# Second layer's attention of a two-block model: q/k norms and rope placed behind the input units, memory units placed in halves inside the softmax

## The chip, the core and the metric

One core of a Trainium2 chip runs the whole program. The metric is device time in microseconds (us), the median over runs. Engines: PE (matmul), DVE (VectorE), ACT (ScalarE), POOL (GpSimd) and SP, which here issues nearly all DMAs. Each engine works through its own queue in order; semaphores join them.

## The reference

A first block of two layers (a state-space mixer, then differential attention, each with a feed-forward part) and a second block of two layers with a memory attention. Sequence 256, width 1024, float32. What matters here is the differential attention of layer 1, and the keys and values of the memory (for both layers of the second block), which are computed in the same stage:

```python
proj = xn @ in_w                                  # 1024 -> 3072: q, k, v
q = apply_partial_rope(rmsnorm(q, q_norm_g), cos, sin)   # norm over heads of 64
k = apply_partial_rope(rmsnorm(k, k_norm_g), cos, sin)
for blk in range(2):                              # 128 queries each
    p = softmax(mask(q . k * scale))              # two maps for each of 8 heads
    attn = p[:, :, 0] - lam * p[:, :, 1]
    outs.append(attn @ v)
o = rmsnorm(o, subln_g) * (1.0 - lambda_init)
x = x + o @ out_w
...
mem_n = rmsnorm_2(mem, mem_norm)
mkv = mem_n @ mem_w_kv[l]                         # l = 0, 1: keys and values, 512 + 512 wide
```

## The kernel before

**Units.** All weights come as a stream of units of 1 MB (128 partitions x 2048 numbers) through a ring of three buffers. SP loads a unit (`raw_weights`), ACT copies it to a rounded high part (`weights_hi`, line 1056), DVE subtracts for the low part (`weights_lo`, line 1608, called the split), and PE multiplies high by high, low by high and high by low: 48 matmuls of 256 columns for a unit. The split of unit u+3 takes the buffer of unit u, so it comes after unit u on PE. An "up" unit (`up_unit`) gives 256 output features in a PSUM bank 4, 5 or 6; DVE scales them by the norm's `rstd` into SBUF (`evacuate`, line 1649). A "down" unit (`down_unit`) accumulates into banks 0 to 3.

**Norms.** `norm` makes the normed input in eight tiles (ACT high, DVE low, lines 1128 and 1673), ACT's squares, DVE's sum over tiles (line 1679), a matmul with ones over the partitions in the middle of the second unit (`norm_sum`, line 605, bank 7) and ACT's logarithm and exponential (lines 1116, 1118) for `rstd`, which the evacuations wait for.

**The stage.** Its order is written out by hand on each engine, with the same places on PE, ACT and DVE:
- 12 input units (q: 0 to 3, k: 4 to 7, v: 8 to 11). In their midst DVE and ACT make the sine and cosine tables and lambda (lines 2075 to 2102 and 1403 to 1406), behind unit 5.
- The memory norm, then 8 memory units. `qk_sum(0)` (4 matmuls of 512 columns in float32, banks 0 to 3) comes behind the second, `qk_sum(1)` behind the third, both after ACT squared all of q and k. ACT takes logarithms of both (line 1417) and then both exponentials (line 1422).
- Eight pairs of q/k tiles, each with the norm (`norm_pair`, DVE, line 2122), a swap matmul on PE (line 904) and the rope on DVE: multiply by cosine, multiply the swapped tile by sine, add (lines 2134, 2136, 2138). Behind each of the first six swaps stands half a memory unit (`woven`, `KV_WOVEN = 3`). Scratch `qk_a` and `qk_b` are single, so the pairs go one after another.
- When all pairs are rotated, 16 transposes of v (`turn_values`) and four copies by ACT.
- `softmax_attention("diff")`: 16 steps, two (of 128 queries) for each of 8 heads. A step on PE: scores of step n+2 (two parts, lines 777 and 797), values of step n-1 (line 818), transposes of step n (line 804). DVE masks, takes maxima and normalises (lines 1847 to 1852 and 1882 to 1893), ACT takes exponentials and copies transposed maps. Between the steps `diff_step` puts the transposes of the memory values (steps 3 and 5, copied by DVE, line 1793) and the first sum of the output norm (`o_sum(0)`, step 11).
- `o_sum(1)`, then four down units. DVE's `norm_heads(1)` (line 2144) comes before the activations of unit 2 are made (ACT line 1145, DVE line 1693).

Later stages use the pattern of half units as well: `softmax_attention("mem0", woven(A_WOVEN))` in the third layer.

Of the kernel before, what the change touches and what calls it, by code (L numbers as in the profile page):

```python
# [42 lines left out]
KV_WOVEN = 3  # L43
# [137 lines left out]
def build_program(nc, A, out):  # L181
    with ExitStack() as ctx:
# [306 lines left out]
        def _(pe):  # L489
# [33 lines left out]
            qk_rotated = c("qk_rotated", -4)  # L523
# [352 lines left out]
            up_unit(first=True)  # L876
            second_up()
            pe.wait_ge(mem_staged.sem, mem_staged.next())
            turn_input(mem_flat.rearrange("p (a n) -> p a n", a=TH))
            more_ups(10)  # L880
            pe.wait_ge(evacuated.sem, evacuated.value())

# [14 lines left out]
            up_unit()  # L897
            pe.wait_ge(qk_logs.sem, qk_logs.next())
            kv_units = woven(KV_WOVEN)
            for j in range(8):  # L900
                pe.wait_ge(qk_normed.sem, qk_normed.next())
                if qk_rotated.due():
                    pe.wait_ge(qk_rotated.sem, qk_rotated.value())
                mm(ps[:, j % 4, :], swap[:], flat(proj[:, 2 * j:2 * j + 2, :]),
                   start=True, stop=True).then_inc(qk_swapped.sem, qk_swapped.plus())
                kv_units(j)
            if qk_rotated.due(4):
                pe.wait_ge(qk_rotated.sem, qk_rotated.value())
            turn_values(16)
# [9 lines left out]

            def diff_step(t):  # L920
# [12 lines left out]
            o_sum(1)  # L933
            pe.wait_ge(bank_free.sem, bank_free.next())
            downs(4)
# [49 lines left out]
        def _(act):  # L985
# [415 lines left out]
            units(6, late=skip, evacuated=1)  # L1401
# [5 lines left out]
            units(5, late=skip, evacuated=1)  # L1407
            act.wait_ge(su_done.sem, su_done.next())
            norm("mem_norm_2", 0, again=True, src=mem_raw, sq=mem_squares)
            act.wait_ge(evacuated.sem, evacuated.next())  # L1410
            for i in range(2):
                f(qk_sq[i], proj[:, 8 * i:8 * i + 8, :], ACT.Square).then_inc(qk_squares.sem, qk_squares.plus())
            one_unit(late=skip)
            one_unit(late=skip)
            for i in range(2):
                act.wait_ge(qk_summed.sem, qk_summed.next())
                f(flat(qk_rn[i]), ps[:, 0:4, :].rearrange("p b t -> p (b t)"), ACT.Ln, bias=eps_col,
                  scale=1.0 / ATT_HD).then_inc(qk_logs.sem, qk_logs.plus())
                one_unit(late=skip)
            act.wait_ge(qk_logs.sem, qk_logs.value())  # L1420
            for i in range(2):
                f(qk_rn[i], qk_rn[i], ACT.Exp, scale=-0.5).then_inc(qk_rstd.sem, qk_rstd.plus())
            kv_units = woven(KV_WOVEN, ahead=True)
            for j in range(8):
                kv_units(j)
# [9 lines left out]
            copy_values(TURNED_BEFORE_DIFF)  # L1435

            def diff_step(t):
                if t == 10:
                    o_square(0)
                elif t == 12:  # L1440
                    o_root(0)
# [76 lines left out]
        def _(dve):  # L1518
# [177 lines left out]
            def downs(n, src, order=None, prepare=lambda j: None, behind=False, fed=0):  # L1696
# [92 lines left out]
            def copy_values(dst, b0):  # L1789

                for i, d in enumerate(dst):
                    dve.wait_ge(turned.sem, turned.next())
                    v.tensor_copy(d, ps[:, b0 + i, :]).then_inc(bank_free.sem, bank_free.plus())
# [277 lines left out]
            units(6, to_proj(0), evacuated=1)  # L2071
# [31 lines left out]
            units(5, to_proj(0), 6, evacuated=1)  # L2103
            dve.wait_ge(su_done.sem, su_done.next())
            to_proj(0)(11, slot[0])
            norm("mem_norm_2", 0, src=mem_raw, sq=mem_squares, total=mem_partial)
            dve.wait_ge(evacuated.sem, evacuated.value())
# [5 lines left out]

            for j in range(4):
                one_unit(to_memory, j)
            kv_units = woven(KV_WOVEN, to_memory, 5, ahead=True)
# [9 lines left out]
            norm_pair(0)  # L2126
            for j in range(8):
                t = proj[:, 2 * j:2 * j + 2, :]
                if j < 7:
                    norm_pair(j + 1)  # L2130
                dve.wait_ge(qk_normed.sem, j + 1)
                if j:
                    dve.wait_ge(qk_rotated.sem, qk_rotated.value())
                tt(qk_a, t, rows(cos[:], 2), ALU.mult).then_inc(step.sem, step.plus())
                dve.wait_ge(qk_swapped.sem, qk_swapped.next())
                tt(qk_b, bank(j % 4), rows(sin[:], 2), ALU.mult).then_inc(step.sem, step.plus())
                dve.wait_ge(step.sem, step.value())
                tt(t, qk_a, qk_b, ALU.add).then_inc(qk_rotated.sem, qk_rotated.plus())
                kv_units(j)
# [6 lines left out]
            def diff_step(t):  # L2146
                if t == 4:
                    copy_values([mem_v[:, l, a, :] for l, a in ((0, 0), (0, 1), (1, 0))], 4)
                elif t == 6:
                    copy_values([mem_v[:, 1, 1, :]], 4)  # L2150
                elif t == 13:
                    norm_heads(0)

            softmax_attention("diff", diff_step)
            downs(4, proj[:, 24:32, :], prepare=lambda j: norm_heads(1) if j == 2 else None)
# [105 lines left out]
```

## Time and profile before

| what | value |
|---|---|
| median of 3 runs | 1978.63 us (1976.62 to 1979.69) |
| profiled execution: span from first to last instruction | 1975.1 us (the page gives no other time for it) |
| instructions | 36463 |
| PE busy | 95% |
| DVE busy | 66% |
| ACT busy | 49% |
| mean DMA rate | 157 GB/s |

Busy shares are of the span. PE busy counts matmuls whose ends are modelled, and at half clock a matmul counts twice as long, so a full PE isn't a PE at its peak: the granted clock has to be read beside it. A place in the trace is given in us from the span's start. A line such as L566 is a line of the kernel file; helpers keep one line for all their callers.

### The profile page before, as it was taken

What the parts mean: (1) busy time and instruction counts of PE and PEld (TensorE: products, weight loads), DVE (VectorE), ACT (ScalarE), POOL (GpSimd) and SP (SyncE); (2) the same over time, 40 slices, a digit from 0 to 9 for tenths busy, and PEclk for the clock granted to TensorE, in tenths of its full rate; (3) what the DMA queues carried; (4) which work ended last, traced back from release to release, by engine and by line L of the source; (5) the groups of instructions that cost most, each with busy time, mean ns of one, the idle gap of its engine ahead of it and who ended that gap; (6) DMA issues with size and microseconds to landing.
All of it is one profiled execution on the core that took longest, in us unless ns stands there. A gap on an engine that the chain in (4) does not pass through costs nothing.

```text
span 1975.1 us, 36463 instructions
## 1 busy us (share of the span) xinstructions
PE 1885.6 (95%) x14979; PEld 1829.2 (93%) x14979; DVE 1298.1 (66%) x1606; ACT 966.6 (49%) x1082; POOL 5.1 (0%) x31
## 2 busy tenths in 40 slices
PE   6989899999998899999999999999999999899997
PEld 6988799999985699999999999999999999799997
DVE  5968677777667487777556667555656556656555
ACT  5744555455463565555344445434544435544333
POOL 1000000000000000000000000000000000000000
PEclk9989999999997799999999999999999999899999
DMA  5632146555531145545554554555545554126551
GB/s 181 188 111 87 63 153 209 172 201 186 170 129 64 35 158 191 189 160 195 180 183 159 169 191 151 192 172 189 183 138 191 191 179 162 65 90 210 173 188 64
DMA packets 237638, 309.17 MB, mean 157 GB/s; under 512 B 8186, under 2 KB 213752, under 8 KB 237560
## 3 DMA queue, kind: packets, MB, share of 16 engines
q1 hardware_dynamic: 236520, 308.03, 47.4%
q8 instruction: 57, 0.93, 0.2%
q14 instruction: 21, 0.17, 0.0%
q10 hardware_dynamic: 1040, 0.03, 0.0%
HBM read 306.99 MB, written 1.05 MB: 156 GB/s over the span
## 4 chain that ended last, share of the span: by engine, by line
PE 59%; DVE 3%; ACT 1%; issue 1%; DVEq 0%; ACTq 0%
PE ps L566 13%; PE ps L567 13%; PE ps L568 13%; PE ps L592 6%; PE ps L594 6%; PE ps L595 6%; DVE weights_lo L1608 1%; PE ps L818 1%; ACT weights_hi L1056 1%; PE ps L804 0%; DVE residual L1661 0%; PE ps L789 0%; DVE normed_lo L1673 0%; DVE scratch L1679 0%; DVE scratch L2235 0%
## 5 line engine op out<-in xcount | busy, mean ns | idle before, releaser
L566 PE MATMUL ps<-normed_hi,weights_hi 128*128 128x256 f32 x3200 | 919.8, 287 | 17.5 <-DVE normed_lo L1673 10.9
L567 PE MATMUL ps<-normed_lo,weights_hi 128*128 128x256 f32 x3200 | 909.8, 284 | 0.0
L568 PE MATMUL ps<-normed_hi,weights_lo 128*128 128x256 f32 x3200 | 909.5, 284 | 0.0
L1608 DVE TENSOR_TENSOR weights_lo<-raw_weights,weights_hi 128x2048 fp32r<-128x2048 f32 x290 | 663.4, 2289 | 279.0 <-ACT weights_hi L1056 278.8
L1056 ACT ACTIVATE weights_hi<-raw_weights 128x2048 fp32r<-128x2048 f32 x290 | 551.2, 1904 | 296.2 <-PE ps L568 120.3
L566 PEld LDWEIGHTS ps<-normed_hi,weights_hi 128*128 128x128 f32 x3200 | 618.6, 193 | 23.1 <-issue 11.0
L567 PEld LDWEIGHTS ps<-normed_lo,weights_hi 128*128 128x128 f32 x3200 | 618.4, 193 | 3.2 <-issue 2.9
L568 PEld LDWEIGHTS ps<-normed_hi,weights_lo 128*128 128x128 f32 x3200 | 618.3, 193 | 0.0
L592 PE MATMUL ps<-down_in_hi,weights_hi 128*128 128x256 f32 x1440 | 409.7, 285 | 6.7 <-DVE down_in_lo L1693 3.6
L594 PE MATMUL ps<-down_in_lo,weights_hi 128*128 128x256 f32 x1440 | 408.5, 284 | 0.0
L595 PE MATMUL ps<-down_in_hi,weights_lo 128*128 128x256 f32 x1440 | 408.4, 284 | 0.0
L592 PEld LDWEIGHTS ps<-down_in_hi,weights_hi 128*128 128x128 f32 x1440 | 277.6, 193 | 8.5 <-issue 5.6
L594 PEld LDWEIGHTS ps<-down_in_lo,weights_hi 128*128 128x128 f32 x1440 | 277.4, 193 | 0.4 <-issue 0.4
L595 PEld LDWEIGHTS ps<-down_in_hi,weights_lo 128*128 128x128 f32 x1440 | 277.5, 193 | 0.0
L1649 DVE TENSOR_TENSOR scratch<-ps,rstd 128x512 f32<-128x512 f32 x144 | 98.8, 688 | 56.2 <-PE ps L568 56.1
L1170 ACT ACTIVATE scratch<-scratch,vectors 128x256 f32<-128x256 f32 x88 | 48.2, 594 | 149.7 <-DVE scratch L1649 130.7
L1729 DVE SCALAR_TENSOR_TENSOR scratch<-scratch,vectors 128x254 f32<-128x254 f32 (+1 forms) x176 | 73.4, 479 | 62.2 <-ACT scratch L1170 62.2
L1202 ACT ACTIVATE down_in_hi<-scratch 128x512 fp32r<-128x512 f32 x66 | 41.6, 630 | 146.1 <-PE ps L595 124.3
L1180 ACT ACTIVATE scratch<-scratch 128x512 f32<-128x512 f32 x44 | 27.8, 632 | 157.1 <-DVE scratch L1649 157.1
L1762 DVE TENSOR_TENSOR down_in_lo<-scratch,down_in_hi 128x512 fp32r<-128x512 f32 x66 | 45.5, 689 | 55.6 <-ACT down_in_hi L1202 55.6
L1649 DVE TENSOR_TENSOR proj<-ps,rstd 128x512 f32<-128x512 f32 (+1 forms) x52 | 35.8, 688 | 48.2 <-PE ps L568 46.0
L1128 ACT ACTIVATE normed_hi<-residual,vectors 128x256 fp32r<-128x256 f32 x88 | 39.3, 500 | 26.2 <-DVE residual L1661 21.2
(241 smaller groups left out, 1134.5 us busy)
## 6 DMA issues: line engine op xcount, KB each, us to landing
raw_weights<-in_ffn_w_gate_up_dram SPq DMA_DIRECT2D x88, 1024.0 KB, 5.1
raw_weights<-in_ffn_up_w_dram SPq DMA_DIRECT2D x44, 1024.0 KB, 5.1
raw_weights<-in_ffn_w_down_dram SPq DMA_DIRECT2D x44, 1024.0 KB, 4.9
raw_weights<-in_ffn_down_w_dram SPq DMA_DIRECT2D x22, 1024.0 KB, 4.9
raw_weights<-in_ssd_in_w_dram SPq DMA_DIRECT2D x20, 1024.0 KB, 5.3
raw_weights<-in_a_w_in_dram SPq DMA_DIRECT2D x14, 1024.0 KB, 5.0
raw_weights<-in_attn_in_w_dram SPq DMA_DIRECT2D x12, 1024.0 KB, 5.2
raw_weights<-in_ssd_out_w_dram SPq DMA_DIRECT2D x8, 1024.0 KB, 4.9
```

The lines of the kernel that those rows point to most:

```text
L566: mm(o, hi, h_hi[:, k, :], start=(k == 0 and a == 0), stop=False, skip_group_check=True)
L567: mm(o, hi, h_lo[:, k, :], start=False, stop=False, skip_group_check=True)
L568: last = mm(o, lo, h_hi[:, k, :], start=False, stop=(k == DK - 1), skip_group_check=True)
L592: mm(o, hi, act_hi[:, s, k, :], start=(first and k == 0 and m % 2 == 0), stop=False, skip_group_check=True)
L594: mm(o, hi, act_lo[:, s, k, :], start=False, stop=False, skip_group_check=True)
L595: ins = mm(o, lo, act_hi[:, s, k, :], start=False, stop=(k == 1), skip_group_check=True)
L1056: f(w_hi[:, s, :], raw[:, s, :], ACT.Copy).then_inc(hi_split.sem, hi_split.plus())
L1170: last = f(f_out[:, w, a, :], f_in[:, w, a, :], ACT.Identity, scale=vcol("ffn_conv_w", conv * 6 * FT + 4 * FT + a + tile), bias=vcol("ffn_ ...
L1608: tt(w_lo[:, s, :], raw[:, s, :], f32(w_hi[:, s, :]), ALU.subtract).then_inc(lo_split.sem, lo_split.plus())
L1649: tt(dst, bank(4 + s), rows(rstd[:], 2), ALU.mult).then_inc(evacuated.sem, evacuated.plus())
L1729: ins = stt(o, f_in[:, w, a, 0:T - d], vcol("ffn_conv_w", conv * 6 * FT + (2 - d) * 2 * FT + a + tile), o, ALU.mult, ALU.add)
L1762: tt(act_lo[:, s, :, :], hidden, f32(act_hi[:, s, :, :]), ALU.subtract).then_inc(hid_ready.sem, hid_ready.plus())
```

## The change

- On PE, `qk_sum(0)` stands behind input unit 4 and `qk_sum(1)` behind unit 8. Swaps of pairs 0 to 5 stand behind input units 6 to 11, in bank 7 for pairs 0 to 3 and banks 0 and 1 for pairs 4 to 7. Swap 6 stands behind the first memory unit and swap 7 behind the second. The 16 transposes of v are four groups of four: two behind unit 11, two behind swap 7.
- ACT squares q behind unit 3 and k behind unit 7, and takes logarithm and exponential behind units 4 and 8. The tables and lambda are made behind unit 1.
- DVE rotates pair n-6 and norms pair n-5 behind unit n. Rope 5 and norm 6 are issued inside the memory norm, behind its sum and split (`renew_and_rotate`); rope 6 and norm 7 behind the first memory unit, rope 7 behind the second.
- Three memory units run before the attention, five in halves behind its first ten steps (`KV_WOVEN = 5`).
- The memory values are transposed between the down units: two groups behind the second sum of the output norm, two behind down unit 1, in banks 4 and 7. DVE copies them behind its split for down units 0 and 1 (`between`). `o_sum(1)` comes behind the first down unit, not in front.

```diff
@@ PE
-            qk_sum(0)
-            up_unit()
-            pe.wait_ge(qk_logs.sem, qk_logs.next())
-            qk_sum(1)
...
+            def swap_pair(j):
+
+                pe.wait_ge(qk_normed.sem, qk_normed.next())
+                if 0 < j < 4:
+                    pe.wait_ge(qk_rotated.sem, j)
+                elif j == 4:
+                    pe.wait_ge(qk_logs.sem, qk_logs.next(2))
+                elif j > 5:
+                    pe.wait_ge(qk_rotated.sem, j - 1)
+                mm(ps[:, STAT if j < 4 else j % 2, :], swap[:], flat(proj[:, 2 * j:2 * j + 2, :]),
+                   start=True, stop=True).then_inc(qk_swapped.sem, qk_swapped.plus())
...
+            for n in range(2, 12):
+                up_unit()
+                if n >= 6:
+                    swap_pair(n - 6)
+                if n in (4, 8):
+                    qk_sum(n // 8)
+            turn_value(0, 2)
+            turn_value(1, 2)
 
             up_unit(first=True)
+            swap_pair(6)
             second_up(mem_partial)
+            swap_pair(7)
+            turn_value(2, 2)
+            turn_value(3, 2)
             up_unit()
+            pe.wait_ge(qk_rotated.sem, qk_rotated.next(8))
+            pe.wait_ge(values_copied.sem, values_copied.next(2))
...
             def diff_step(t):
-                if t == 3:
+                kv_units(t)
+                if t == 11:
                     pe.wait_ge(evacuated.sem, evacuated.value())
-                    turn_memory(4, 0, 0)
-                    turn_memory(5, 0, 1)
-                    turn_memory(6, 1, 0)
-                elif t == 5:
-                    pe.wait_ge(bank_free.sem, bank_free.next(3))
-                    turn_memory(4, 1, 1)
-                elif t == 11:
                     o_sum(0)
 
             softmax_attention("diff", diff_step)
+            down_unit(first=True)
             o_sum(1)
-            pe.wait_ge(bank_free.sem, bank_free.next())
-            downs(4)
+            pe.wait_ge(out_read.sem, out_read.value(1))
+            turn_memory(4, 0, 0)
+            turn_memory(STAT, 0, 1)
+            down_unit()
+            pe.wait_ge(bank_free.sem, bank_free.next(2))
+            turn_memory(4, 1, 0)
+            turn_memory(STAT, 1, 1)
+            down_unit()
+            pe.wait_ge(bank_free.sem, bank_free.next(2))
+            down_unit(last=True)
@@ ACT
-            units(6, late=skip, evacuated=1)
+            one_unit(late=skip)
+            one_unit(late=skip)
             act.wait_ge(trig_in.sem, trig_in.next())
...
+            for n in range(2, 11):
+                one_unit(late=skip)
+                if n in (3, 7):
+                    qk_square(n // 4)
+                if n in (4, 8):
+                    qk_root(n // 8)
@@ DVE
+            for n in range(2, 11):
+                one_unit(to_proj(0), n)
+                if n >= 6:
+                    rotate_pair(n - 6)
+                if n >= 5:
+                    norm_pair(n - 5)
             dve.wait_ge(su_done.sem, su_done.next())
             to_proj(0)(11, slot[0])
+
+            def renew_and_rotate():
+                split_next()
+                rotate_pair(5)
+                norm_pair(6)
+
+            norm("mem_norm_2", 0, src=mem_raw, sq=mem_squares, total=mem_partial, renew=renew_and_rotate)
+            dve.wait_ge(evacuated.sem, evacuated.value())
+            one_unit(to_memory, 0)
+            rotate_pair(6)
+            norm_pair(7)
+            one_unit(to_memory, 1)
+            rotate_pair(7)
+            kv_units = woven(KV_WOVEN, to_memory, 3, ahead=True)
...
                     if j < n - 2:
                         split_next()
+                    between(j)
...
+            def copy_memory(j):
+                if j < 2:
+                    copy_values([mem_v[:, j, a, :] for a in range(TH)], (4, STAT))
```

## Rows read from the trace of the kernel before

**Rows 1.** Page, parts 1 and 2: busy time; granted clock in 40 slices (tenths).
```profile
PE 1885.6 (95%) x14979; PEld 1829.2 (93%) x14979; DVE 1298.1 (66%) x1606; ACT 966.6 (49%) x1082; POOL 5.1 (0%) x31
...
PEclk9989999999997799999999999999999999899999
```
**Rows 2.** Busy time by stretch; columns: stretch, length, PE, PEld, DVE, ACT, POOL, clock.
```profile
477.57:535.40 57.83, 57.83 (x483) 57.62 (x481) 37.69 (x41) 22.55 (x15) 0.00 (x0) 1.00 0.60 193
535.40:553.21 17.81, 15.30 (x106) 13.40 (x107) 10.67 (x12) 15.37 (x17) 0.00 (x0) 1.00 0.34 116
553.21:562.39 9.18, 9.18 (x58) 7.26 (x57) 6.67 (x5) 7.39 (x5) 0.00 (x0) 1.00 0.57 194
575.35:597.42 22.07, 22.07 (x157) 19.42 (x156) 21.39 (x29) 5.97 (x4) 0.00 (x0) 1.00 0.38 133
597.42:608.81 11.39, 5.67 (x22) 3.61 (x20) 9.10 (x10) 4.30 (x5) 0.00 (x0) 0.76 0.38 112
608.81:645.69 36.88, 34.00 (x113) 20.86 (x114) 26.90 (x84) 17.22 (x64) 0.00 (x0) 0.64 0.07 23
645.69:666.60 20.91, 17.17 (x44) 9.34 (x43) 10.98 (x33) 10.95 (x29) 0.00 (x0) 0.58 0.00 0
666.60:694.75 28.15, 26.53 (x197) 24.53 (x198) 11.92 (x14) 16.45 (x19) 0.00 (x0) 0.91 0.24 76
```
**Rows 3.** Instructions in time, DVE, one pair; columns: start, duration, engine, line.
```profile
576.68 0.69 DVE L2138 TENSOR_TENSOR proj<-scratch 128x512 f32<-128x512 f32 x1
...
577.89 0.74 DVE L2122 SCALAR_TENSOR_TENSOR proj<-proj,vectors,scratch 128x512 f32<-128x512 f32 x1
578.55 0.69 DVE L2134 TENSOR_TENSOR scratch<-proj,cos 128x512 f32<-128x512 f32 x1
```
**Rows 4.** Instructions in time, DVE, first of the tables and first behind them.
```profile
505.12 0.28 DVE L2075 CAST scratch<-scratch 128x256 f32<-128x256 int32 x1
...
510.33 0.68 DVE L1649 TENSOR_TENSOR proj<-ps,rstd 128x512 f32<-128x512 f32 x1
```
**Rows 5.** Instructions in time, the memory norm on DVE and PE.
```profile
540.65 3.89 DVE L1679 TENSOR_REDUCE proj<-proj 128x256 f32<-128x2048 f32 x1 [1.32 <-ACT proj L1131]
544.45 2.28 DVE L1608 TENSOR_TENSOR weights_lo<-raw_weights,weights_hi 128x2048 fp32r<-128x2048 f32 x1
...
545.38 0.60 PE L605 MATMUL ps<-proj,ones 128*128 128x256 f32 x2
...
548.25 0.69 DVE L1649 TENSOR_TENSOR mem_k<-ps,rstd 128x512 f32<-128x512 f32 x1 [1.51 <-ACT rstd L1118]
```
**Rows 6.** Busy time by stretch: a wait of PE and what follows it.
```profile
1450.30:1452.70 2.40, 0.00 (x1) 0.02 (x1) 2.40 (x4) 2.30 (x6) 0.00 (x0) 1.00 0.05 21
1453.40:1456.70 3.30, 3.30 (x18) 3.30 (x17) 1.94 (x5) 0.30 (x1) 0.00 (x0) 0.50 0.91 313
```
**Rows 7.** Instructions in time, PE, attention steps at full clock.
```profile
628.06 0.71 PE L818 MATMUL ps<-scratch 128*128 128x128 f32 x4
628.70 0.48 PE L797 MATMUL ps<-proj 64*128 64x128 f32 x2
629.12 0.33 PE L804 MATMUL ps<-ident,scratch 128*128 128x128 f32 x1
629.38 0.70 PE L777 MATMUL ps<-proj 64*128 64x256 f32 x2
630.00 0.49 PE L818 MATMUL ps<-scratch 128*128 128x128 f32 x2
```
**Rows 8.** Busy time by stretch: four steps of the third layer's attention with half units.
```profile
1102.98:1118.87 15.89, 15.89 (x130) 15.67 (x129) 9.48 (x21) 7.51 (x16) 0.00 (x0) 1.00 0.41 134
```
**Rows 9.** Instructions in time, ACT and DVE, behind the attention.
```profile
668.72 1.29 DVE L1693 TENSOR_TENSOR down_in_lo<-proj,down_in_hi 128x512 fp32r<-128x512 f32 x2 [4.56 <-ACT down_in_hi L1145]
...
671.92 1.11 ACT L1116 ACTIVATE proj<-ps,columns 128x1024 f32<-128x1024 f32 x1 [1.41 <-PE ps L917]
...
680.13 2.29 DVE L1608 TENSOR_TENSOR weights_lo<-raw_weights,weights_hi 128x2048 fp32r<-128x2048 f32 x1 [1.04 <-ACT weights_hi L1056]
```

More of the change, by code:

```diff
@@ new lines, in turn_value @@
+            def turn_value(i, behind):
+                a, b = i % 2, i // 2
+                pe.wait_ge(evacuated.sem, evacuated.value(-behind))
+                if i >= 2:
+                    pe.wait_ge(values_copied.sem, values_copied.next())
+                turn_tiles(2 + a, [proj[:, 16 + 4 * b + h, a * P:(a + 1) * P] for h in range(4)])
+            up_unit(first=True)
+            second_up()
+            pe.wait_ge(mem_staged.sem, mem_staged.next())
+            turn_input(mem_flat.rearrange("p (a n) -> p a n", a=TH))
@@ L895, in _ @@
-            qk_sum(1)
-            up_unit()
[L897 to L906, printed above, removed]
@@ L1400, in _, with qk_square, qk_root, copy_value @@
             norm("norm_mix_g", DK)
-            units(6, late=skip, evacuated=1)
+            def qk_square(i):
+                f(qk_sq[i], proj[:, 8 * i:8 * i + 8, :], ACT.Square).then_inc(qk_squares.sem, qk_squares.plus())
+            def qk_root(i):
+                act.wait_ge(qk_summed.sem, qk_summed.next())
+                f(flat(qk_rn[i]), ps[:, 0:4, :].rearrange("p b t -> p (b t)"), ACT.Ln, bias=eps_col,
+                  scale=1.0 / ATT_HD).then_inc(qk_logs.sem, qk_logs.plus())
+                act.wait_ge(qk_logs.sem, qk_logs.value())
+                f(qk_rn[i], qk_rn[i], ACT.Exp, scale=-0.5).then_inc(qk_rstd.sem, qk_rstd.plus())
+            def copy_value(i):
+                a, b = i % 2, i // 2
+                act.wait_ge(turned.sem, turned.next())
+                f(v_tok[:, a, 512 * b:512 * b + 512], ps[:, 2 + a, :],
+                  ACT.Copy).then_inc(values_copied.sem, values_copied.plus())
+            one_unit(late=skip)
+            one_unit(late=skip)
             act.wait_ge(trig_in.sem, trig_in.next())
@@ L1406, in _, with renew_and_copy @@
             f(cols[:, 4:6], cols[:, 6:8], ACT.Exp).then_inc(lam_exp.sem, lam_exp.plus())
-            units(5, late=skip, evacuated=1)
-            act.wait_ge(su_done.sem, su_done.next())
-            norm("mem_norm_2", 0, again=True, src=mem_raw, sq=mem_squares)
+            for n in range(2, 11):
[4 more added lines that the diff above has]
+                    qk_root(n // 8)
+            act.wait_ge(su_done.sem, su_done.next())
+            turned.n = TURNED_BEFORE_DIFF
+            def renew_and_copy():
+                split_next()
+                copy_value(0)
+                copy_value(1)
+            norm("mem_norm_2", 0, again=True, src=mem_raw, sq=mem_squares, renew=renew_and_copy)
             act.wait_ge(evacuated.sem, evacuated.next())
-            for i in range(2):
-                f(qk_sq[i], proj[:, 8 * i:8 * i + 8, :], ACT.Square).then_inc(qk_squares.sem, qk_squares.plus())
             one_unit(late=skip)
             one_unit(late=skip)
[L1415 to L1422, printed above, removed]
+            copy_value(2)
+            copy_value(3)
             kv_units = woven(KV_WOVEN, ahead=True)
-            for j in range(8):
-                kv_units(j)
             def o_square(i):
@@ L1694, in feed, with downs @@
                    ALU.subtract).then_inc(hid_ready.sem, hid_ready.plus())
-            def downs(n, src, order=None, prepare=lambda j: None, behind=False, fed=0):
+            def downs(n, src, order=None, prepare=lambda j: None, behind=False, fed=0, between=lambda j: None):
                 s, order = (slot[0] + behind) % RING, order or range(n)
@@ L2146, in diff_step, with prepare_heads @@
             def diff_step(t):
[L2147 to L2151, printed above, removed]
-                    norm_heads(0)
+                kv_units(t)
+                if t == 13:
+                    norm_heads(0)
+            def prepare_heads(j):
+                if j == 2:
+                    norm_heads(1)
+            def copy_memory(j):
+                if j < 2:
+                    copy_values([mem_v[:, j, a, :] for a in range(TH)], (4, STAT))
             softmax_attention("diff", diff_step)
-            downs(4, proj[:, 24:32, :], prepare=lambda j: norm_heads(1) if j == 2 else None)
+            downs(4, proj[:, 24:32, :], prepare=prepare_heads, between=copy_memory)
             norm("norm_ffn_g", DK, residual(), ahead=True)
```

48 lines of the change are left out of this document (17 added, 31 removed).

## The prediction

> **What bounds the kernel now.** I read the page first: over the span the matmul engine (PE) is busy 95%, VectorE (DVE) 66%, ScalarE (ACT) 49%, and the row of the granted clock shows 7s in slices 13 and 14 [rows 1]. So the kernel is PE-bound except where PE waits or runs at half clock, and the change touches just one such place. The second view is a table of busy times by stretch, cut at the borders of the work that the change moves [rows 2]. The reader is to see three kinds of stretch. Ten input units in 57.83 us, PE full at clock 1.00. A middle with added matmuls and waits (535.40 to 608.81, of which the last 11.39 us hold only 5.67 us of PE). The softmax attention, 36.88 + 20.91 us at clock 0.64 and 0.58, whose matmuls are few. The four output units follow in 28.15 us. All of it, 477.57 to 694.75, is 217.18 us; a unit is 48 matmuls, 57.83 / 10 = 5.78 us at full clock. Everything else in the program is unchanged, so my sum is the new length of these 217.18 us. The span is 1975.1 us; no other time of the profiled execution is given, and the median of the three timed runs (1978.63) is 3.5 us above the span. I take that 3.5 us as constant.
>
> I number the units of this stage 0 to 19: 0 to 11 input, 12 to 19 memory. "su11" is the end of unit 11 (535.40 before).
>
> **Units 2 to 11.** Two q/k sums move in between. One unit with one sum takes 9.18 us (the stretch from 553.21 [rows 2]), so a sum costs 9.18 - 5.78 = 3.40 us on PE, and two 6.8. Five of the eight swap matmuls (pairs 0 to 4) move in. Six half units and six swaps take 22.07 us [rows 2], so one swap costs 22.07 / 6 - 2.89 = 0.79 us; with the waits of the next sentence I take 0.86. DVE per unit from unit 6 on: evacuation, split of the next weights, then three rope operations at 0.6 to 0.7 us start to start and one norm at 0.66 [rows 3]. It waits until ACT's split is ready, 1.95 us after a unit ends, so it is through at 1.95 + 2.29 + 1.93 + 0.66 = 6.85 us after that end; PE needs 5.78 + 0.86 = 6.64 us. The norm that the next swap waits for is thus late by about 0.1 to 0.25 us, five times: 0.5 us. It can't grow, since a late DVE no longer waits for ACT (its own work is 5.5 us).
>
> The tables for the rope (sine, cosine, lambda) now run right behind unit 1 instead of unit 5. DVE spends 510.33 - 505.12 = 5.21 us on them [rows 4]. They start when DVE is through with the splits of unit 1, at 484.65 by its place before. Then DVE evacuates unit 2 at 489.9, splits until 493.6 (PE wants that split for unit 5 at 494.9, so it is hidden), evacuates unit 3 until 494.3, and only then may ACT square q (1.85 us): ready at 496.3. PE finishes unit 4 at 494.87 and stands 1.4 us before the first sum. The bounds are 0, if the square is early, and 3. The second square is ready in time, and ACT's logarithm and exponential (4 x 1.3 to 2.0 us behind a sum) end about when the next unit does; their cover is the two units of lead that the ring of three weight buffers gives. Stretch: 57.83 + 6.8 + 4.3 + 0.5 + 1.4 = 70.8 us, 13.0 more.
>
> **Behind unit 11, up to the attention.** Before, 73.41 us (su11 to 608.81), with all eight memory units (46.2 us) in it. Now three, and two new waits. Swap 6 stands on PE behind unit 12 and waits for norm 6, which DVE issues behind the memory norm's reduction. In the trace that reduction ends 9.1 us after su11 and the split behind it at 546.7 [rows 5]; rope 5 and norm 6 add 1.93 + 0.66: ready at su11 + 13.9. PE by then has done swap 5 (0.9), two transposed groups (0.8) and unit 12: through at su11 + 7.6. A stall of 6.3 us. Queued behind it on PE is the sum of the memory norm, in the middle of unit 13. It goes out at 13.9 + 0.86 + 2.93 = 17.7 and the first use of its result on DVE is 2.87 us later (545.38 to 548.25 before [rows 5]): 20.6. ACT's split follows (22.6), DVE's (24.9), rope 6, norm 7: 27.5. Swap 7 waits for that, while PE ended unit 13 at 21.1: second stall, 6.4 us. Then swap 0.86, two groups 0.8, unit 14 5.86: the attention starts at su11 + 35.0. DVE's last rope ends at 32.2, hidden. Bounds of the two stalls together: 0 if I misread which norm is awaited, 15.
>
> **What an idle PE costs in clock.** A wait of 2.40 us with no matmul is followed by 3.3 us at clock 0.50 under dense matmuls [rows 6], that is the lower level, 1.2 instead of 2.4 GHz; the loss is half of it, 1.7 us. Idle stretches of 1.2 to 1.3 us at 535.4 and 548.8 are followed by clock 1.00 [rows 2]. So I charge 1.3 us behind the first stall (only up to the norm's sum) and 1.7 behind the second: 38.0 us instead of 35.0. Change of this stretch: 38.0 - 73.4 = -35.4.
>
> **The attention** now carries five units in halves, one in each of its first ten steps. PE's own work in a step at full clock: two score matmul pairs and the values, 0.42 + 0.64 + 0.42 or 0.62 + 0.42 + 0.62 us start to start [rows 7], mean 1.57. For a half unit with its transposes the layer-3 attention has a pattern: four steps in 15.89 us at clock 1.00 [rows 8], 3.97 each, less its 0.87 of scores and values, 3.10. Step: 4.67 us. DVE has 2.7 us of its own per step (26.90 us over ten steps [rows 2]) and 0.5 x (0.69 + 2.29) = 1.5 of evacuation and split: 4.2, below 4.67, so it is covered; ACT has about 2.7. The first step lasts 8.1 us (5.0 until the first transpose, against 5.9 before at half clock, then 3.1), nine more 42.0, 0.5 for a possible clock loss: 50.6. From there to the last value: scores and values 1.5 until transpose 10, then the 20.91 us [rows 2], plus 0.9 because ACT's split and square hold the copy that values 10 waits for, less 0.5 for a clock that starts high: 22.8. Attention 73.4 us against 57.8: +15.6. Bounds: -4 (all six last steps at full clock), +9 (step at 5.5).
>
> **The output units.** Unit 0 no longer waits behind the second output sum, but its activations are ready only 2.85 us after the last value: DVE makes their low halves from 668.72 [rows 9], 0.7 us each, and the last value ended at 666.60. Unit 0 with 1.5 us of low clock ends at 10.1, the sum at 11.9. Then comes the third new wait. Two transposed groups, unit 1 (5.8), and PE waits for two copies that DVE issues only behind heads' norm, two activation splits and a weight split. Before, ACT's logarithm started at 671.92 and DVE's split ended at 682.42, 10.5 us later [rows 9]; 0.45 in front, and two copies at 0.6 behind: 12.1 us behind the sum, at 24.0. PE is through at 18.6: it stands 5.4 us. Two groups, two units and 1.7 of clock: 24.0 + 0.85 + 11.55 + 1.7 = 38.1 us against 28.15: +9.9. The last copies end before unit 2 does. Bounds: +2 (no stall, no clock loss), +13.
>
> **Sum**: 13.0 - 35.4 + 15.6 + 9.9 = +3.1 us. Without any clock loss (3.0 + 0.5 + 1.5 + 1.7) it would be -3.6. DMA isn't in it: the loads run ahead of the ring and the stretch moves the same bytes. 1978.63 + 3.1 = 1981.7; forecast 1981.8 us.
>
> The Trainium skill, "TensorE: Matmul & The Clock Gate", section "HAM oscillation", says that only idle gaps longer than those of [rows 6] should throttle. By that rule the 2.85 us in front of output unit 0 would cost no clock and the sum would be 1.5 us lower; the trace disagrees with it at 1450.3 us, so I go by the row.
>
> **Rivals.**
> *The weaving wins.* PE stays dense, the clock holds through the three stalls and through the last steps of the attention: -3.6, a 2.8 us shorter tail (the second output sum of the softmax stretch at full clock 1.8 less, score matmuls 1.0), gives 1972.2. For it: the pattern of [rows 8]; against it [rows 6] and the clock 0.58 of the last six steps. The Trainium skill, "Perfetto Trace Analysis", section "Optimization Strategy", says that interleaving regimes with different bounds may pay; the layer-3 rows agree, which is why this rival gets 0.2.
> *The steps don't fit.* The step's chain (scores, DVE mask and maximum, ACT exponentials, DVE normalise, transpose) is longer here than in layer 3, and splits of 2.29 and 1.9 us stand in it. If PE waits before each transpose, a step takes 5.5 us: 10 x 0.83 = +8.3, 1990. It decides from a step over 5.0 us. For it: over the ten steps before, DVE is at 26.90 of 36.88 us and ACT at 17.22, so no engine but a half-clock PE was full and the chain may set part of a step; against: 0.5 us of spare DVE time per step, and that exponentials and maxima work one and two steps ahead of their transpose. Chance 0.2. This or the sum itself ends on the slow side.
> *The hiding only moves.* The pairs aren't covered by units, the waits are only half as long as I have them, and both cancel: 1978.6. Against it is that the gain before the attention is 22 us by count of units. Chance 0.1.
>
> **How the numbers follow.** My forecast has 0.5. What can be told from no change is about 0.2%, 4 us: 1974.7 to 1982.6. Of the 0.5, whose own range is 1978 to 1986, 0.26 lie within, 0.22 above, 0.02 below. The weaving: 0.16 faster, 0.04 same. The steps: 0.2 slower. The last: 0.02 faster, 0.08 same. Together faster 0.20, same 0.38, slower 0.42. The range 1973.5 to 1989.5 leaves out about half of the first rival's and half of the second's chance.
>
> **What would show it.** Right: PE idle about 6 us each in front of swaps 6 and 7 (released by DVE's norm), about 5 us in front of the memory transposes between the output units (released by DVE's copy), clock 0.50 behind each; woven steps near 4.7 us at clock 1.00; attention start near 586, last value near 660, end of the output units near 698. Wrong: a swap 6 without a wait, steps above 5 us, or no 0.50 behind the stalls.

## The result, and the profile after

The changed kernel takes 1985.25 us (median of 5 runs, 1984.58 to 1988.75) against 1978.63 us (5 runs of the kernel before, 1976.62 to 1980.83). The ratio is 1.0037, 95% interval 1.0024 to 1.0049: slower by 0.37%, 7 us, by more than measurement can hide. The forecast was 1981.8 us with slower as the likeliest side; its range held the time, but the change is 6.6 us where 3.2 was forecast, about double.

The page of the profile says little: busy shares and clock look as before [rows 1]. Span, busy time and granted clock after:

```profile
span 1983.5 us, 36419 instructions
...
PE 1878.3 (95%) x14979; PEld 1828.1 (92%) x14979; DVE 1298.0 (65%) x1606; ACT 966.7 (49%) x1084; POOL 5.0 (0%) x31
...
PEclk9999999999989799999999999999999999999999
```

The work is the same (1606 DVE instructions both times, PE's 14979 matmuls as well), so the time is order alone. The table by stretch of the changed kernel, cut at the same five events as the prediction's: start of unit 2, end of unit 11, first scores, step 10, last value, and the end of the output units. Columns: stretch, length, busy time of PE, PEld, DVE, ACT, POOL, clock.

```profile
478.95:552.48 73.53, 69.90 (x510) 62.85 (x508) 50.95 (x62) 38.69 (x25) 0.00 (x0) 1.00 0.49 161
552.48:591.57 39.09, 26.53 (x171) 23.23 (x169) 22.67 (x26) 16.13 (x20) 0.00 (x0) 0.83 0.27 90
591.57:643.63 52.06, 49.87 (x331) 42.00 (x330) 39.41 (x90) 23.00 (x63) 0.00 (x0) 0.97 0.28 93
643.63:667.47 23.84, 17.77 (x52) 9.97 (x51) 13.88 (x35) 14.73 (x35) 0.00 (x0) 0.67 0.19 64
667.47:706.06 38.59, 30.84 (x214) 29.66 (x214) 14.13 (x18) 16.22 (x19) 0.00 (x0) 0.81 0.17 55
```

| stretch | before [rows 2] | forecast | after |
|---|---|---|---|
| units 2 to 11 | 57.8 | 70.8 | 73.5 |
| end of unit 11 to first scores | 73.4 | 38.0 | 39.1 |
| first scores to last value | 57.8 | 73.4 | 75.9 |
| output units | 28.2 | 38.1 | 38.6 |
| sum | 217.2 | 220.3 | 227.1 |

The stage is 9.9 us longer. PE's waits in it, by what they waited for (total, times, longest). Three long ones are new: the two of over 6 us in the first row, and the second row. The wait for `down_in_lo` stands in front of output unit 0, the last one in front of the first q/k sum:

```profile
PE ps L891 <- DVE proj L2155: 13.7, 4, 6.4
...
PE ps L661 <- DVE mem_v L1834: 4.8, 1, 4.8
PE ps L592 <- DVE down_in_lo L1733: 3.0, 1, 3.0
PE ps L879 <- ACT scratch L1423: 2.4, 1, 2.4
```

L891 is the swap, L2155 the pair norm, L661 a group of transposes, L1834 the copy of a memory value. On PE's own time line (start, duration, operation, idle before it) the three new ones stand in front of swap 6, swap 7 and the second pair of memory transposes, and the norm's sum (L605) sits between the first two, as the prediction had it:

```profile
566.53 2.07 PE L891 MATMUL ps<-proj,rope_swap 128*128 128x512 f32 x2 [6.41 <-DVE proj L2155]
...
571.80 0.60 PE L605 MATMUL ps<-proj,ones 128*128 128x256 f32 x2
...
581.41 2.08 PE L891 MATMUL ps<-proj,rope_swap 128*128 128x512 f32 x2 [6.15 <-DVE proj L2155]
...
691.73 1.97 PE L661 MATMUL ps<-ident,proj 128*128 128x128 f32 x8 [4.79 <-DVE mem_v L1834]
```

Behind each PE is full, but at the lower clock, 1.2 GHz (clock column 0.50):

```profile
566.60:569.60 3.00, 3.00 (x8) 1.97 (x9) 0.00 (x0) 0.00 (x0) 0.00 (x0) 0.50 0.57 195
581.50:586.60 5.10, 5.10 (x18) 3.96 (x19) 4.54 (x5) 1.19 (x2) 0.00 (x0) 0.50 0.58 183
691.80:695.90 4.10, 4.10 (x20) 4.10 (x21) 3.27 (x3) 0.00 (x0) 0.00 (x0) 0.50 0.89 282
```

The span differs by 8.4 us and the stage by 9.9: the 1.4 us in front of it and the 2.9 us behind it have the same instructions in both kernels. Behind the stage the kernel before took 1272.6 us in its profile and the changed one 1269.8; more on that below.

### The profile page after: what moved, and what is told of

The parts are those of the page before. It is cut to its first block, busy times and chain, and to the rows that moved or that the text cites. A ratio compares the mean times of both kernels' runs of the same rounds, so it can differ in the third digit from the quotient of the medians.

```text
span 1983.5 us, 36419 instructions
## 1 busy us (share of the span) xinstructions
PE 1878.3 (95%) x14979; PEld 1828.1 (92%) x14979; DVE 1298.0 (65%) x1606; ACT 966.7 (49%) x1084; POOL 5.0 (0%) x31
## 4 chain that ended last, share of the span: by engine, by line
PE 58%; DVE 3%; ACT 1%; issue 1%; DVEq 0%; ACTq 0%
PE ps L566 13%; PE ps L568 13%; PE ps L567 13%; PE ps L592 6%; PE ps L594 6%; PE ps L595 6%; DVE weights_lo L1648 1%; ACT weights_hi L1076 1%; PE ps L818 1%; PE ps L804 0%; DVE residual L1701 0%; PE ps L789 0%; DVE normed_lo L1713 0%; DVE scratch L1719 0%; DVE scratch L2293 0%
## 5 line engine op out<-in xcount | busy, mean ns | idle before, releaser
L566 PE MATMUL ps<-normed_hi,weights_hi 128*128 128x256 f32 x3200 | 922.0, 288 | 17.2 <-DVE normed_lo L1713 9.5
L592 PEld LDWEIGHTS ps<-down_in_hi,weights_hi 128*128 128x128 f32 x1440 | 278.8, 194 | 11.2 <-issue 8.3
L1770 DVE SCALAR_TENSOR_TENSOR scratch<-scratch,vectors 128x254 f32<-128x254 f32 (+1 forms) x176 | 73.4, 479 | 62.1 <-ACT scratch L1190 62.1
```

The source lines that it names most:

```text
L566: mm(o, hi, h_hi[:, k, :], start=(k == 0 and a == 0), stop=False, skip_group_check=True)
L592: mm(o, hi, act_hi[:, s, k, :], start=(first and k == 0 and m % 2 == 0), stop=False, skip_group_check=True)
L1770: ins = stt(o, f_in[:, w, a, 0:T - d], vcol("ffn_conv_w", conv * 6 * FT + (2 - d) * 2 * FT + a + tile), o, ALU.mult, ALU.add)
```

## The experiments

All times are medians, with the ratio to the kernel before run on the same chip. "Stage" is the stretch of the table above, 227.1 us in the changed kernel; it comes from one profile of each version. From its start to the last value the changed kernel and the version with the copies first, which have the same instructions there, take 188.5 us both. But a stretch can also move by itself: units 2 to 11 take 75.2 us instead of 73.5 in two versions that don't touch them (filled and shifted, below).

**Swaps one unit later.** Tells a stall made by the order from a bound of DVE.

```diff
             up_unit(first=True)
-            swap_pair(6)
             second_up(mem_partial)
-            swap_pair(7)
+            swap_pair(6)
             turn_value(2, 2)
             turn_value(3, 2)
             up_unit()
+            swap_pair(7)
```

> Changed kernel with one edit: on PE, swap 6 stands behind the second memory unit and swap 7 behind the third, so that the memory norm's sum goes out in the middle of the second unit without waiting for norm 6. Theory (the two stalls of 6.4 and 6.2 us come from the order: swap 6 holds back the norm's sum, and with it the first evacuation and norm 7): both stalls go, and their clock loss; the attention starts about 25 us behind the end of input unit 11 instead of 39.1, and the kernel takes 14 us less than the changed one, 1971 us. Rival (the stretch is bound by DVE's own chain of reduction, splits and ropes 5 to 7, whatever PE does in it): only the clock loss of 3 us comes back, 1982 us, and PE waits the same time in front of the attention.

Measured: 1970.46 us (1970.26 to 1971.65), ratio 0.996 (0.9947 to 0.9973). From the end of unit 11 to the first scores it took 24.6 us instead of 39.1. The time line of PE in this version; swap 6 now waits 0.35 us, and the sum goes out 9.0 us earlier behind unit 11 than in the changed kernel (561.75 - 551.39 = 10.4 against 571.80 - 552.48 = 19.3):

```profile
561.75 0.60 PE L605 MATMUL ps<-proj,ones 128*128 128x256 f32 x2
...
565.56 1.13 PE L891 MATMUL ps<-proj,rope_swap 128*128 128x512 f32 x2 [0.35 <-DVE proj L2155]
```

And the row of that stretch, at clock 1.00:

```profile
551.39:576.00 24.61, 22.44 (x170) 20.29 (x168) 22.66 (x26) 16.03 (x20) 0.00 (x0) 1.00 0.32 104
```

The theory holds. The stall of swap 7 is gone too; what is left is a wait of 1.9 us in front of the first scores, for DVE's last rope. The attention takes 0.5 us more than in the changed kernel, so the whole stage is 13.9 us shorter. With the two swaps one unit later the change is a gain of 0.4% instead of a loss of 0.37%: these two lines decided its sign.

**Copies first.** Tells whether the third stall is worth its length.

```diff
             down_unit(first=True)
-            o_sum(1)
             pe.wait_ge(out_read.sem, out_read.value(1))
             turn_memory(4, 0, 0)
             turn_memory(STAT, 0, 1)
+            o_sum(1)
             down_unit()
...
                 if j == 2:
+                    copy_memory(0)
                     norm_heads(1)
...
-            downs(4, proj[:, 24:32, :], prepare=prepare_heads, between=copy_memory)
+            downs(4, proj[:, 24:32, :], prepare=prepare_heads,
+                  between=lambda j: copy_memory(1) if j == 1 else None)
```

> Changed kernel with one edit in the output units: PE transposes the first two memory blocks in front of the second output sum, and DVE copies them while it waits for that sum's root, before the heads' norm; the second pair is copied behind output unit 1. Theory (PE's wait of 4.8 us there is DVE's copies standing behind norm, splits and weight split): the wait and the clock loss behind it go, 6.5 us less than the changed kernel, 1978.8 us. Rival (the activations of output unit 2 are late anyway, since they need the same root and norm): the wait moves in front of output unit 2, 1 us less at most, 1984 us.

Measured: 1984.98 us (1982.93 to 1985.81), ratio 1.0031 (1.0019 to 1.0042); the profiled run is the fastest of the six. Neither theory is right as put. In the trace the wait of 4.8 us is gone, a wait of 1.23 us for the second pair of copies stands in front of the last unit, and the output units take 33.2 us instead of 38.6, with the clock at 0.88 instead of 0.81. So the edit did in the stage nearly what was expected (5.4 of 6.5 us). But the part behind the stage, whose instructions are the same, took 4.0 us more:

```profile
666.55:699.74 33.19, 29.00 (x213) 27.87 (x213) 14.22 (x18) 16.21 (x19) 0.00 (x0) 0.88 0.20 64
699.74:1973.50 1273.76, 1247.04 (x10204) 1236.19 (x10202) 805.19 (x855) 590.10 (x623) 0.00 (x0) 0.99 0.50 166
```

The same row of the changed kernel:

```profile
706.06:1975.81 1269.75, 1243.00 (x10204) 1232.29 (x10202) 805.03 (x855) 590.14 (x622) 0.00 (x0) 0.99 0.50 167
```

One place where the 4 us arise is the wait of 3.38 us in the third layer, the same in both. Behind it the changed kernel spends 3.4 us at half clock, then is at full clock:

```profile
1193.65:1197.03 3.38, 0.00 (x0) 0.03 (x1) 2.22 (x4) 2.43 (x2) 0.00 (x0) 1.00 0.88 298
1197.60:1201.00 3.40, 3.40 (x19) 3.40 (x18) 2.71 (x4) 0.63 (x1) 0.00 (x0) 0.51 0.21 46
1201.10:1204.40 3.30, 3.30 (x30) 3.30 (x29) 1.28 (x2) 0.63 (x1) 0.00 (x0) 1.00 0.76 267
```

The version with the copies first is already at half clock before the wait ends, and stays there longer:

```profile
1187.33:1190.71 3.38, 0.02 (x1) 0.05 (x1) 2.24 (x4) 2.43 (x2) 0.00 (x0) 0.88 0.88 299
1190.80:1196.70 5.90, 5.90 (x28) 5.90 (x29) 4.51 (x5) 1.26 (x2) 0.00 (x0) 0.50 0.47 158
```

Over the whole part behind the stage, half clock adds up to 29.3 us here and 17.1 us in the changed kernel.

**Both edits.**

> Both edits together. Theory: the places are in series on PE, so the gains add: 1985.3 - 14 - 6.5 = 1965 us, faster than the kernel before by 0.7%. Rival (a common bound such as the weight stream, which ran ahead in the stalls, takes part of it back): 1972 us or more.

Measured: 1971.39 us (1970.03 to 1972.07), ratio 0.9963 (0.995 to 0.9975), no faster than the swaps alone and 6 us above the theory's 1965. Stage 207.9 us against 213.2 of the swaps alone, again 5.3 us less, and again 1273.8 us behind the stage against 1269.8. The stage gains add; the time doesn't show the second.

**Not woven.** `KV_WOVEN = 0`, five more `up_unit()` in front of the attention, the same on ACT and DVE.

> Changed kernel with the five woven memory units in front of the attention instead of inside it (KV_WOVEN = 0, eight whole units in front); all else as changed. Theory (the halves fill PE's idle time and keep the clock at its upper level): the attention costs 54.7 us alone (57.8 before less 3.1 of memory transposes) and the units 28.9, 83.6 together against 52.1 + 23.8 = 75.9 woven: 7.7 us more, 1993 us. Rival (the attention's chain is simply stretched by each half unit, so weaving gains nothing): 1985 us, within 2.

Measured: 1995.62 us (1994.55 to 2003.65), ratio 1.0098 (1.0081 to 1.0116), 16 us slower than before and 10 us slower than woven, 10.5 us longer in the stage than woven. The theory holds, with a larger number. Its attention, without any unit in it, runs at clock 0.59, and needs 58.5 us although its 16 transposes are gone:

```profile
585.00:620.50 35.50, 35.50 (x291) 35.37 (x289) 16.13 (x12) 10.36 (x7) 0.00 (x0) 0.98 0.46 150
620.50:679.00 58.50, 50.79 (x141) 28.99 (x140) 38.20 (x115) 29.74 (x93) 0.00 (x0) 0.59 0.11 35
```

**Stalls filled.** In each of the three stalls, in front of the wait, matmuls into a free bank that nothing reads:

```diff
+            def fill(n, b):
+                for _ in range(n):
+                    mm(ps[:, b, 0:T], h_hi[:, 0, 0:P], h_hi[:, 0, :], start=True, stop=True)
...
+            pe.wait_ge(evacuated.sem, evacuated.value(-2))
+            fill(46, 4 + slot[0])
             swap_pair(6)
             second_up(mem_partial)
+            pe.wait_ge(evacuated.sem, evacuated.value(-2))
+            fill(44, 4 + slot[0])
             swap_pair(7)
...
             down_unit()
+            pe.wait_ge(o_rstd.sem, o_rstd.next(2))
+            fill(34, 5)
             pe.wait_ge(bank_free.sem, bank_free.next(2))
```

> Changed kernel with matmuls that nothing uses in its three new stalls (46 in front of swap 6, 44 in front of swap 7, 34 in front of the memory transposes behind output unit 1, 0.12 us each, each block shorter than the stall it stands in). The waits themselves stay. Theory (besides the idle time, each stall costs half of the stretch at clock 0.50 that follows it: 3.1, 5.2 and 4.2 us of such time behind the three in the changed kernel's trace): clock 1.00 behind all three and 5.5 us less, 1979.8 us. Rival (what follows the stalls waits for DVE anyway, so PE's clock is not on the path): no gain, 1985 us, or more where the added matmuls come late.

Measured: 1983.97 us (12 runs, 1977.32 to 1985.4), ratio 1.0017 (1.0008 to 1.0027). In the trace the half clock behind all three is gone and the waits are down to 0.7 to 1.0 us, since the filling stands in them; the clocks of the useful matmuls behind are full. The stage takes 223.1 instead of 227.1 us, 4.0 less. But units 2 to 11, ahead of all three stalls, took 1.7 us more in this trace: the same wait of 2.45 us in front of the first q/k sum was followed by half clock here and by full clock in the changed kernel. First the sum there in the changed kernel, then in this one, then units 2 to 11 in this one (73.53 us in the changed kernel):

```profile
498.90:502.04 3.14, 3.14 (x9) 1.47 (x9) 2.16 (x3) 1.75 (x1) 0.00 (x0) 1.00 1.07 361
```

```profile
499.10:503.93 4.83, 4.83 (x8) 2.05 (x9) 3.10 (x3) 1.74 (x1) 0.00 (x0) 0.65 1.08 361
479.14:554.37 75.23, 71.60 (x510) 63.43 (x509) 50.96 (x62) 38.68 (x25) 0.00 (x0) 0.98 0.49 157
```

So the clock's share of the three stalls is 5.7 us: 3.8 behind the two swaps (39.1 to 35.3 us) and 1.9 in the output units (38.6 to 36.7). The theory had 5.5, the forecast 1.3 + 1.7 + 1.7 = 4.7. In the time only 1 to 4 us arrive, depending on whether medians or ratios are compared; the profiled run was one with 1273.7 us behind the stage. Two of the twelve runs lie at 1977.4, some 6 us below the others; their mean granted clock is 0.981, that of the others 0.975 to 0.978.

**The output part alone**, on the kernel before: PE, DVE and `between` as in the change, the transposes taken from `diff_step`.

> Kernel before with only the change's last part: memory values transposed and copied between the output units, second output sum behind the first of them; the attention is rid of its 16 transposes, nothing else is changed. Theory (the order between the output units costs 10.4 us as in the changed kernel, against 3.1 us taken out of the attention): 7.3 us slower than before, 1987 us. Rival (transposes and copies are cheaper between dense output units than between the softmax steps): no slower than before, 1979 us or less.

Measured: 1990.6 us (1984.98 to 1992.06), ratio 1.0054 (1.0041 to 1.0068), 11 us slower than before. The theory's sign is right and the loss of the median is larger by 4 us. The profiled run is the fastest of the five, 5.6 us under the median, so its rows show the stage (11.2 us longer than before) and not what the other runs lost. From first scores to last value it takes 59.3 us, not 3.1 less than the 57.8 of before but 1.5 more, with 16 matmuls fewer:

```profile
608.80:668.10 59.30, 52.34 (x140) 29.79 (x140) 35.67 (x113) 28.16 (x92) 0.00 (x0) 0.56 0.04 14
604.00:654.00 50.00, 46.99 (x125) 27.90 (x126) 31.68 (x96) 22.51 (x75) 0.00 (x0) 0.50 0.07 21
668.10:705.93 37.83, 30.08 (x213) 28.84 (x213) 14.13 (x18) 16.22 (x19) 0.00 (x0) 0.86 0.17 57
```

The middle row says why: 50 us at half clock without a break. In the kernel before, PE went to full clock for 10 us of this stretch [rows 7], and that began at 627.3, near the end of the 12 transposes of step 3 (from 625.26 on). In these two profiles the transposes paid for themselves.

**Best version.** Swaps one unit later; all memory transposes in front of and behind output unit 0, all copies before the heads' norm; a sine of one column ahead of ACT's wait for the angles. The diff, without the swaps:

```diff
+            f(cols[:, 60:61], cols[:, 60:61], ACT.Sin)
             act.wait_ge(trig_in.sem, trig_in.next())
...
-            down_unit(first=True)
-            o_sum(1)
             pe.wait_ge(out_read.sem, out_read.value(1))
             turn_memory(4, 0, 0)
             turn_memory(STAT, 0, 1)
-            down_unit()
+            down_unit(first=True)
             pe.wait_ge(bank_free.sem, bank_free.next(2))
             turn_memory(4, 1, 0)
             turn_memory(STAT, 1, 1)
+            o_sum(1)
+            down_unit()
             down_unit()
...
+                    copy_memory(0)
+                    copy_memory(1)
                     norm_heads(1)
```

> Changed kernel with swaps 6 and 7 one unit later; memory transposes in the 2.96 us in which PE waits for the first output unit's activations, and behind that unit, all copies by DVE before the heads' norm; and a small sine ahead of the wait for the angles, so that the table load of 1.28 us runs early. Theory (each is a wait on PE's path: the load 1.3 us of the 2.4 us wait in front of the first q/k sum, transposes and a 1.2 us wait for copies 2 us): 3.3 us less than the version with both edits, 1968 us. Rival (the rest of the program gives back a few us through the clock, as it did there): 1971 us.

Measured: 1962.34 us (1961.15 to 1966.91), ratio 0.9918 (0.9905 to 0.993): 0.8% faster than the kernel before, 1.2% faster than the changed one. Stage 204.7 us, 3.2 us less than with both edits, as expected. The time is 9 us less, where 3.3 was expected and 1968 us forecast: of the difference, 4.1 us lie behind the stage, which took 1269.7 us here and 1273.8 with both edits, and no edit of this version aimed at that:

```profile
652.60:684.09 31.49, 29.91 (x212) 28.41 (x213) 14.24 (x18) 16.22 (x19) 0.00 (x0) 0.88 0.21 68
684.09:1953.75 1269.66, 1242.94 (x10204) 1232.23 (x10202) 805.13 (x855) 590.31 (x623) 0.00 (x0) 0.99 0.50 167
```

**Shifted.** 14 matmuls that nothing uses, in front of the last output unit of the version with both edits.

> The version with both edits (1971.4 us) plus 14 matmuls that nothing uses, 1.7 us, in front of its last output unit, so that everything behind it comes 1.7 us later. In its trace the program behind the stage took 1273.8 us with 29.3 us at half clock, in the changed kernel 1269.8 with 17.1, with the same instructions. Theory (where the clock's low stretches fall keeps a fixed place against the start of the program, so a shift of 1.7 us moves all later waits to the better place): behind the stage 1270 us again, 1969 us in all. Rival (the place is drawn anew in each run): 1973 us, and the part behind the stage anywhere between.

Measured: 1972.79 us (1970.32 to 1973.02), ratio 0.9963 (0.995 to 0.9976), 1.4 us more than without the shift; 1273.4 us behind the stage. The shift came out larger than meant: the part behind the stage starts 3.3 us later, not 1.7, since here too half clock followed the wait in front of the first q/k sum and units 2 to 11 took 75.2 us. The shift did not bring the better case, which speaks against a fixed place but doesn't rule it out. That the place is drawn in each run isn't shown by it either.

**Kept warm.** The best version with 8 unused matmuls in each of the steps 11 to 15 and behind the last value.

```diff
                     o_sum(0)
+                if t > 10:
+                    fill(8, 4)
 
             softmax_attention("diff", diff_step)
+            fill(8, 4)
```

> The best version (1962.3 us) plus 8 matmuls that nothing uses (0.96 us at full clock) in each of the attention's steps 11 to 15, which have no memory unit, and 8 behind the last value. In that version's trace the steps run at half clock nearly throughout, and the first output unit takes 8.0 us instead of 5.8. Theory (the low clock of these steps is a cost by itself: the output norm's first sum 1.8 us and the first output unit 2.2 us longer than at full clock, score matmuls 1 us): clock 1.00 in most of this stretch and 5 us less, 1957 us. Rival (the steps are bound by the chain over ACT and DVE and the added matmuls stand in front of the next scores, at half clock 1.9 us each): the clock stays low or the added time eats the gain, 1962 us or more.

Measured: 1961.16 us (1961.0 to 1962.54), ratio 0.9907 (0.989 to 0.9924); not to be told from the best version. In the stage it gains 2.8 us (201.9 against 204.7), but in its profile the part behind the stage took 4.2 us more. The clock did what the theory says. First the last steps and most of output unit 0 of the best version, then the last steps and all of output unit 0 of this one, then the part behind its stage:

```profile
643.20:660.30 17.10, 13.41 (x50) 10.49 (x51) 8.15 (x20) 7.84 (x21) 0.00 (x0) 0.50 0.00 1
```

```profile
641.00:660.00 19.00, 15.71 (x119) 14.10 (x118) 8.92 (x22) 7.86 (x23) 0.00 (x0) 1.00 0.00 1
```

```profile
679.23:1953.11 1273.88, 1247.19 (x10204) 1236.27 (x10202) 805.23 (x855) 590.15 (x622) 0.00 (x0) 0.99 0.50 166
```

Output unit 0 gained its 2.0 us (6.0 instead of 8.0), but steps 10 to 15 together got only 0.8 us shorter (23.1 instead of 23.9), since their chain runs over ACT and DVE, and the first output norm's sum still took 3.6 us at half clock, before the filling could act. Half right: 2.8 of the 5 us in the stage, 1.2 us between the medians.

## Why the prediction was right, by its steps

**Units 2 to 11: +13.0 forecast, +15.7 measured.** The wait in front of the first q/k sum was 2.4 us, not 1.4. The 5.21 us for DVE's tables come from the kernel before, where ACT's table load for the sine runs ahead of ACT's wait for the angles (line 1403, at 502.89, in the shadow of DVE's work). After the change it runs behind that wait, and the tables take 6.5 us:

```profile
488.64 1.28 ACT L1441 ACT_TABLE_LOAD   x1 [5.62 <-DVE scratch L2129]
489.94 0.42 ACT L1441 ACTIVATE sin<-scratch 128x256 f32<-128x256 f32 x1
```

A sine ahead of the wait brought it to 1.1 us in the best version. Norms came late by 1.2 us in all, not 0.5: 1.0 of it is a wait in front of swap 4, because ACT starts the weight split that follows unit 9 0.7 us late, out of the second exponential, an engine I had called covered. The rest is mostly the swap's price, 0.99 us behind a whole unit (units come at 6.77 us instead of 5.78), not 0.86, five times.

**End of unit 11 to first scores: -35.4 forecast, -34.3 measured.** Both stalls in their places and sizes (6.3 and 6.4 forecast, 6.41 and 6.15 measured), by the order that the prediction named; moving the swaps brought 14.5 us in this stretch, where 14 was expected. The clock's loss was a little larger than the 3.0 us assumed: PE is at half clock for 3.1 and 5.2 us, and filling the stalls gave 3.8 us back.

**Attention: +15.6 forecast, +18.1 measured.** The woven step is right: steps 1 to 9 go from 600.75 to 643.63, 4.76 us each against 4.67, without a wait in front of any transpose, so the rival of steps that don't fit is out. The ten steps took 52.1 us, not 50.6: 0.6 us of that is the first step, where the clock fell behind a wait of 1.98 us and I had put 0.5 us for it, and 0.9 the other nine. From step 10 on it was 23.8 us, not 22.8.

**Output units: +9.9 forecast, +10.4 measured.** The wait for the copies was 4.8 us (5.4 forecast), and output unit 0 took 8.0 us, mostly at half clock, instead of 7.3. The clock was low from the last steps on, without a break over the wait of 2.96 us, so this place doesn't show whether such a wait lowers it by itself:

```profile
658.40:675.30 16.90, 11.52 (x42) 9.01 (x43) 6.96 (x18) 7.55 (x21) 0.00 (x0) 0.50 0.00 1
```

**The 3.5 us between span and time.** I took this as constant from the median. In every later profile the run's own time is 1.7 us above its span (1985.25 against 1983.5 here), so the profiled execution of before was one of 1976.8 us, near its fastest run, not the median. It did not enter the sum, which is a difference of stretches, but the forecast adds that difference to the median, and the median of before is 1.8 us above its profiled execution.

**The rivals.** Weaving wins: its part on the clock is right inside the ten steps (0.97), and a PE without the stalls does beat the kernel before, but this change has the stalls. The hiding only moves: out, the attention starts 17.2 us earlier than before. The three terms called clock loss were 5.7 us when filled, of 4.7 assumed.

So each step of the sum held and erred to the same side by 0.5 to 2.7 us; the sum was 6.8 us short in the stage. The time shows only 3.5 us more than forecast: the stretches in front of and behind the stage differ by 1.5 us the other way, and the spans compare a fast run of before, 1.8 us under its median, with a middle one of the changed kernel. That the time came closer than the stage is luck; that the loss came from the three stalls is not. In the kernel before, taking the 16 transposes out of the attention gained nothing (59.3 against 57.8 us); whether they would cost or help in the woven attention no run shows.

## What to carry to other kernels

When work is put behind the units of a full engine, list for each moved instruction what it waits for on the other engines and what then stands behind it in its own queue: here a swap of 0.9 us that waited for a norm held back a sum that needed neither, and the next swap waited for work behind that sum, 14.5 us in all. Move both one unit further, and the same change gains. Judge small edits by the stretch they touch as well as by the whole time, for a few us can come and go elsewhere in the same program.

## What the hardware showed

- A stretch of sparse matmuls can be slow by its clock as well as by its waits. The attention of the kernel before ran at clock 0.56 with its transposes removed and took longer with fewer instructions (59.3 against 57.8 us); in the changed kernel half units between its first ten steps held these at 0.97.
- Matmuls that nothing uses in a stall remove the half clock behind it: 5.7 us for 124 of them in three stalls. As a cure for a stall it is worth much less than taking the stall away (for two of the three, 3.8 against 14.5 us).
- The same wait can cost clock or not. The wait of 2.45 us in front of the first q/k sum is in seven of the traces; half clock followed it in two (3.4 us of it, 1.7 us of time), full clock in five.
- The same 10204 matmuls behind the stage took 1269.5 to 1269.8 us in five profiles (17 us of it at half clock) and 1272.6 to 1273.9 us in six others (26 to 29 us), by how long the clock stays low behind the same waits. No edit sorts them: the kernel before and the kept-warm version are among the long ones, the best version and the one with the swaps later among the short. A shift of 3.3 us didn't undo it. There is one profile of each version, so whether a kernel always meets the same case is open; but two kernels show that runs of one kernel differ with the clock: filled, two runs of 1977 us at 0.981 and ten of 1983 to 1985 at 0.975 to 0.978; output part alone, 1985 us at 0.971, 1986 at 0.969 and 1991 to 1992 at 0.965. In the profiles it takes back 4.0 of 5.4 us (copies first), 4.0 of 5.7 (filled) and more than the 2.8 (kept warm).
